# Stage ends and opening of a six-stage transformer kernel: earlier transposes, a direct high part, and a moved ada row

### Which function is being tuned?

```python
def modulate(x, shift, scale):
    return x * (1 + scale[:, None, :]) + shift[:, None, :]

def swiglu(x, w_gate, w_up, w_down):
    return (jax.nn.silu(x @ w_gate) * (x @ w_up)) @ w_down

# first block: mods = silu(c) @ w_ada + b_ada
n = modulate(rmsnorm(h, g_pre[l, 0]), shift(0), scale(0))
f = swiglu(n, w_ffn_gate[l, 0], w_ffn_up[l, 0], w_ffn_down[l, 0])
h = h + 0.5 * gate(0) * rmsnorm(f, g_post[l, 0])
...
# second block, which has no norm after a stage
h = modulate_2(rms_norm(x, ffn1_norm[l]), sh1, sc1)
x = x + 0.5 * g1[:, None, :] * swiglu_2(h, ffn1_w_gate[l], ffn1_w_up[l], ffn1_w_down[l])
...
return rms_norm(x, final_norm)
```

### What does the change do?

- The first pair of tile 0 is transposed twice, the second copy into another PSUM bank. ScalarE makes the high part of that pair straight from PSUM with shift and scale; VectorE makes both columns of the pair's `nT` from the first copy, once the next pair's transposes are done, for the low part.
- At the ends of F0, F1 and F2 the first 512 columns of the next piece's high part are copied ahead of the last hidden chunk, and VectorE makes that piece's whole low part before it gates tile 0. Before, the low part was cut at column 1408 and finished between the residual and tile 1's gating.
- Tile 1's first gating waits for ScalarE's square of that bank; before, ScalarE's square waited for the gating.
- At the ends of F2 and M2 the transposes of the next stage's tile 0 are issued ahead of the last three products of tile 1.
- In the opening one of the ada rows of the second half moves from TensorE to VectorE, the other row sums on TensorE are spread one to a block, the last row and the fold follow block 12 instead of block 9, and five idle products ahead of F0 go.

```diff
-        ON_DVE = [[0, 1, 2, 3, 4, 5, 6], [0, 1, 4, 5, 6]]
-        ON_PE = [[7], [2, 3, 7]]
+        ON_DVE = [[0, 1, 2, 3, 4, 5, 6], [0, 1, 3, 4, 5, 6]]
+        ON_PE = [[7], [2, 7]]
+        TURNED_EARLY = ["M2", "F3"]
+        NEXT_B = ["F0", "F1", "F2"]
...
-        ON_ACT = [(0, 0, 0), (0, 1, 0), (0, 1, 1), (1, 0, 0), (1, 0, 1), (1, 1, 0), (1, 1, 1)]
+        ON_ACT = [(0, 1, 0), (0, 1, 1), (1, 0, 0), (1, 0, 1), (1, 1, 0), (1, 1, 1)]
...
+        def turned_twice(f, t, pair):
+
+            return f != "F0" and (t, pair) == (0, 0)
+
+        def second_at(i):
+
+            return ps[:, 1, i * P:(i + 1) * P]
...
             def norm_hi(f, t, pairs):
...
+                    if turned_twice(f, t, j):
+                        act.wait_ge(n_tr, pair_count(f, t, j))
+                        for k in range(2):
+                            last = act.activation(nT_hi[:, k, cols], second_at(k), ACT.Identity,
+                                                  scale=mod_col[:, NORM[f], 0, k:k + 1], bias=mod_col[:, NORM[f], 1, k:k + 1])
+                        last.then_inc(n_hi, 1)
+                        continue
...
             def output_squares(stage, t):
...
-                    if t and n == 0:
-                        act.wait_ge(gated_first, STAGES.index(stage) + 1)
-                    else:
-                        output_ready(act, stage, t, n)
+                    output_ready(act, stage, t, n)
...
+                if next_b:
+                    s, use = next_b
+                    act.wait_ge(raw_loaded[s], use * 32 + 32)
+                    act.wait_ge(w_used[s], use)
+                    copy(hi(s)[:, 0:HI_CUT], raw(s)[:, 0:HI_CUT]).then_inc(first_hi, 1)
                 act.wait_ge(h_ready, NC * (FFN.index(f) + 1))
                 for j in range(2):
                     copy(nT_hi[:, j, :], h_act[:, j, :]).then_inc(ht_hi, 1)
                 if next_b:
-                    split_hi(*next_b, n)
+                    copy(hi(s)[:, HI_CUT:PIECE], raw(s)[:, HI_CUT:PIECE]).then_inc(hi_ready[s], 1)
...
             def norm_cols(f, t, pair):
 
                 cols = mod_col[:, NORM[f]]
-                dve.wait_ge(n_tr, pair_count(f, t, pair))
+                dve.wait_ge(n_tr, pair_count(f, t, pair + 1 if turned_twice(f, t, pair) else pair))
...
             def gated(stage, t, n):
 
-                if stage in POST and (t, n) != (1, 0):
+                if stage in POST:
                     dve.wait_ge(fsq_done, 4 * POST[stage] + 2 * t + n + 1)
...
             def boundary(stage, next_b=None):
 
                 f = AFTER[stage]
-                if next_b:
+                if stage in NEXT_B:
+                    s, use = next_b
+                    dve.wait_ge(first_hi, len(OPENERS) + NEXT_B.index(stage) + 1)
+                    dve.tensor_tensor(lo(s)[:, 0:HI_CUT], raw(s)[:, 0:HI_CUT], hi(s)[:, 0:HI_CUT].bitcast(F32), ALU.subtract)
+                    dve.wait_ge(hi_ready[s], use + 1)
+                    lo_rest(s, HI_CUT)
+                elif next_b:
                     lo_begin(*next_b, LO_CUT)
                 residual(stage)
-                if next_b:
+                if stage in ("M1", "M2"):
                     lo_rest(next_b[0], LO_CUT)
...
+                    if turned_twice(f, t, pair):
+                        for k in range(2):
+                            last = pe.transpose(second_at(k), y_row[:, 0, k * P:(k + 1) * P], ident[:])
+                        last.then_inc(n_tr, 1)
...
             def last_tile(pieces, turn):
...
                         for j in range(2):
+                            if turn and n and is_last and j == 1:
+                                turn()
                             last = down_tile(s, xh, xl, 1, j, n, False, is_last and j == 1)
...
-                    for _ in range(2 if i < 6 else 1):
-                        next(early, None)
-                    if i == 9:
+                    next(early, None)
+                    if i == 12:
...
-            spin(5)
             ffn("F0")
...
+                    if t and n:
+                        row_group(s, banks[n], NB, None, 4, tiles=(t,), ks=range(3))
+                        norm_transposes("F3", 0)
+                        row_group(s, banks[n], NB, None, 4, stop=True, tiles=(t,), ks=[3]).then_inc(w_used[s], 1)
+                        continue
```

More of the change, by code:

```diff
@@ L24 @@
 LO_CUT = 1408
+HI_CUT = 512
 OUT_CUT = 704
@@ L424, in norm_at @@
         def norm_at(f, t, pair, i):
-            if f != "F0" and (t, pair, i) == (0, 0, 1):
-                return ps[:, 1, 0:P]
             at = (2 * (pair % 2) if f == "F0" else 0) + i
             return ps[:, norm_bank(f, t, pair), at * P:(at + 1) * P]
+        def turned_twice(f, t, pair):
+            return f != "F0" and (t, pair) == (0, 0)
+        def second_at(i):
+            return ps[:, 1, i * P:(i + 1) * P]
         def wait(e, s, v):
@@ L1274, in norm_lo @@
                 dve.wait_ge(n_hi, pair_count(f, t, pair))
+                if turned_twice(f, t, pair):
+                    cols_ready(dve, f, t, pair)
                 dve.tensor_tensor(nT_lo[:, k, c], nT[:, k, c], nT_hi[:, k, c].bitcast(F32), ALU.subtract).then_inc(n_lo, 1)
@@ L1972, in norm_transposes @@
                         last = pe.transpose(norm_at(f, t, pair, i), y_row[:, t, k * P:(k + 1) * P], ident[:])
-                    last.then_inc(n_tr, 1)
+                    if not turned_twice(f, t, pair):
+                        last.then_inc(n_tr, 1)
             def norm_waits(first_norm, tiles, kk):
@@ L2066, in downs, with last_downs @@
                 last.then_inc(w_used[s], 1)
-            def last_downs(f):
+            def last_downs(f, turn=None):
                 i = FFN.index(f) * NC
@@ L2073, in last_downs @@
                     if t:
-                        last_tile(((s0, use0), (s1, use1)))
+                        last_tile(((s0, use0), (s1, use1)), turn)
                         return
@@ L2087, in last_downs, with last_tile @@
                         last.then_inc(out_bank, 1)
-            def last_tile(pieces):
+            def last_tile(pieces, turn):
                 for n in range(2):
@@ L2116, in first_rows @@
                 for t in range(T):
-                    if t == 0:
+                    if t == 0 and f not in TURNED_EARLY:
                         norm_transposes(f, t)
@@ L2249, in ffn @@
                 body(f, NC - 1, first=lambda: sum_folds(f))
-                last_downs(f)
+                last_downs(f, (lambda: norm_transposes("M2", 0)) if AFTER[f] in TURNED_EARLY else None)
             def spin(n):
```

### What does the profiler show before the change?

How to read it: one execution, slowest core, us unless ns; L and a number is a source line. 1 busy time by engine, 2 the same in 40 slices (tenths; PEclk the granted TensorE clock), 3 DMA queues, 4 the chain that set the end, 5 groups by cost and what they waited for, 6 DMA issues and landing times.

```text
span 1085.2 us, 16391 instructions
## 1 busy us (share of the span) xinstructions
PE 1066.1 (98%) x6226; PEld 934.8 (86%) x6226; DVE 853.9 (79%) x939; ACT 548.9 (51%) x669; POOL 48.5 (4%) x78
## 2 busy tenths in 40 slices
PE   7999999999999999999999999999999999999997
PEld 6999999889988788888978888898887778888886
DVE  6889888778887888888778988877876787666665
ACT  4444343564765754444564444445654456444452
POOL 1000000111220100000010000000100000000001
PEclk9999999999999999999999999999999999999999
DMA  9999998467424599997579999844562536666651
GB/s 337 384 405 389 389 402 270 140 160 227 138 79 155 194 343 311 316 319 235 189 248 358 337 367 344 275 171 136 180 209 102 194 117 231 229 215 232 215 175 59
DMA packets 147205, 265.28 MB, mean 244 GB/s; under 512 B 9833, under 2 KB 104534, under 8 KB 142038
## 3 DMA queue, kind: packets, MB, share of 16 engines
q1 hardware_dynamic: 145440, 261.30, 70.1%
q0 software_dynamic: 1056, 3.17, 0.9%
q10 hardware_dynamic: 662, 0.16, 0.1%
HBM read 263.34 MB, written 1.27 MB: 244 GB/s over the span
## 4 chain that ended last, share of the span: by engine, by line
PE 90%; DVE 4%; ACT 2%; issue 1%; POOL 1%; DMA 0%; POOLq 0%; SPq 0%; DVEq 0%; ACTq 0%
PE ps L2021 18%; PE ps L1952 12%; PE ps L1953 11%; PE ps L1954 11%; PE ps L2027 10%; PE ps L2002 7%; PE ps L2004 6%; PE ps L2005 6%; PE ps L2178 1%; PE ps L2256 1%; ACT w_hi L851 1%; PE ps L2551 1%; DVE x_res L1422 1%; PE ps L2161 1%; DVE nT L1268 1%
## 5 line engine op out<-in xcount | busy, mean ns | idle before, releaser
L851 ACT ACTIVATE w_hi<-w_raw 128x2048 fp32r<-128x2048 f32 (+3 forms) x172 | 317.9, 1854 | 255.3 <-PE ps L1954 93.6
L1245 DVE TENSOR_TENSOR w_lo<-w_raw,w_hi 128x2048 fp32r<-128x2048 f32 (+1 forms) x160 | 360.3, 2254 | 101.3 <-ACT w_hi L851 100.4
L2021 PE MATMUL ps<-nT_both,w_hi 128*128 128x512 f32 x864 | 210.8, 391 | 0.0
L2021 PEld LDWEIGHTS ps<-nT_both,w_hi 128*128 128x128 f32 x864 | 158.8, 188 | 30.7
L2002 PE MATMUL ps<-nT_both,w_hi 128*128 128x256 f32 x576 | 164.8, 286 | 0.0
L2005 PE MATMUL ps<-nT_both,w_lo 128*128 128x256 f32 x576 | 163.1, 283 | 0.0
L2004 PE MATMUL ps<-nT_both,w_hi 128*128 128x256 f32 x576 | 163.1, 283 | 0.0
L1337 DVE SCALAR_TENSOR_TENSOR arena<-arena,c_act 128x3072 f32<-128x3072 f32 (+2 forms) x49 | 129.4, 2651 | 0.0
L1952 PE MATMUL ps<-w_hi,hT_hi 128*128 128x512 f32 x320 | 125.1, 391 | 0.0
L1953 PE MATMUL ps<-w_lo,hT_hi 128*128 128x512 f32 x320 | 125.1, 391 | 0.0
L1954 PE MATMUL ps<-w_hi,hT_lo 128*128 128x512 f32 x320 | 124.6, 389 | 0.0
(11 more groups left out here) (326 smaller groups left out, 1269.1 us busy)
## 6 DMA issues: line engine op xcount, KB each, us to landing
arena<-in_w_ada SPq DMA_DIRECT2D x16, 1536.0 KB, 10.7
arena<-in_ada_w SPq DMA_DIRECT2D x16, 1536.0 KB, 8.3
w_raw<-in_w_in SPq DMA_DIRECT2D x44, 512.0 KB, 4.6
w_raw<-in_ffn_w_down SPq DMA_DIRECT2D x44, 512.0 KB, 4.1
w_raw<-in_w_ffn_down SPq DMA_DIRECT2D x42, 512.0 KB, 4.8
w_raw<-in_ffn_w_gate SPq DMA_DIRECT2D x42, 512.0 KB, 4.2
w_raw<-in_ffn_w_up SPq DMA_DIRECT2D x42, 512.0 KB, 5.1
w_raw<-in_w_ffn_gate SPq DMA_DIRECT2D x41, 512.0 KB, 6.9
```

Source lines behind the costliest of these rows:

```text
L851: copy = lambda o, i: act.activation(o, i, ACT.Copy)
L1245: dve.tensor_tensor(lo(s, n), raw(s, n), hi(s, n).bitcast(F32), ALU.subtract).then_inc(lo_ready[s], 1)
L2021: pe.matmul(ps[:, i, :], hi(s)[:, cols], nT_both[:, 4 * half + k].rearrange("p a n -> p (a n)"), start=(half == 0 and k == 0), stop=False, ...
```

### What were the times without the change?

| | |
|---|---|
| time, median of 3 runs | 1088.76 us (1086.9 to 1089.09) |
| profiled execution, its own time | 1086.96 us |
| profiled execution, span | 1085.2 us |
| TensorE (PE) busy | 1066.1 us, 98% |
| VectorE (DVE) busy | 853.9 us, 79% |
| ScalarE (ACT) busy | 548.9 us, 51% |
| GpSimd (POOL) busy | 48.5 us, 4% |
| chain that ended last | PE 90%, DVE 4%, ACT 2%, issue 1%, POOL 1% |
| mean granted TensorE clock | 0.997 |

### What happened to the run time?

The edit hardly moved the run time (+0.44%).

The changed kernel takes 1092.31 us (median of 6 runs, 1091.92 to 1092.47) against 1087.1 us for the kernel before in the same comparison: ratio 1.0044, 95% interval 1.0034 to 1.0055. By the ratio it is slower by about 4.8 us, by the medians by 5.2 us. (The 1088.76 us of the page before are the median of three of these six runs of the kernel before, 1086.9, 1088.76 and 1089.09 us.) The profiled executions went from a span of 1085.2 to 1090.6 us, 5.4 us more. The mean granted TensorE clock went from 0.997 to 0.995; about 2 of the 5.4 us lie behind that small number.

The account below looks back on a forecast made before the run. TensorE, busy 98% of the span, was taken as the bound, so the change acts only in the opening and at stage ends; 3.0 + 0.3 - 0.3 - 1.4 = +1.6 us gave 1090.3 us, range 1086.4 to 1092.6 us.

Parts of the forecast that it names:

- the three outcomes named: Whole kernel's time against the kernel before: faster by over 0.2% 0.22, within 0.2% 0.42, slower 0.36.
- The ends of F0, M1 and F1: Stage ends: VectorE's delay makes TensorE products that already wait for the third pair about 1.0 us later, +3.0 us in all.
- it stands still for 0.53 us until the second pair is transposed: Ends of F0, M1, F1: VectorE's first column waits for the second pair's transposes, about 0.45 us.
- it makes two columns: Ends of F0, M1, F1: VectorE makes two columns where it made one, about 0.33 us more.
- the gating that waits for ScalarE's square: Ends of F0, M1, F1: second tile's first gating waits for ScalarE's square, so VectorE reaches the norm row 0.27 us later.
- The low part of the next piece, made ahead of the gating: Stage ends F0, M1, F1: it frees VectorE before a point where it waits anyway; no separate size given.
- The direct high part from PSUM: Ends of F0, M1, F1: making the high part straight from PSUM saves only about 0.1 us.
- The strongest way to the other side: ScalarE's earlier squares and direct high part release TensorE; ends give back about 0.5 us each, 1085.0 us; no own chance.
- The ends of F2 and M2: Transposes start before the last three products, but VectorE's second column and wait eat most: about +0.3 and -0.3 us.
- The opening: Before F0: one ada row moves from TensorE to VectorE and the idle products go: -1.4 us.
- the fold of the row sums: Opening: it comes about 1.0 us earlier, the moved row filling VectorE's wait of 1.00 us for its next row.

### Why was the forecast right at the stage ends, and where its opening term failed?

The forecast was slower by 1.6 us, 1090.3 us, with 1086.4 to 1092.6 us as the range. The changed kernel took 1092.31 us, at the upper edge of the range; it is slower by 4.8 us by the ratio, three times the forecast. That the time came out as near as it did was partly luck: it was counted from 1088.76 us, the median of three runs, and in the comparison the kernel before took 1087.1 us. The likeliest of the three outcomes named, a change within 0.2% (0.42), did not come; it was slower by 0.44%, and slower by over 0.2% had been given 0.36. There were two causes, and only one had been seen.

**The ends of F0, M1 and F1: forecast +1.0 us each, measured +0.95, +0.93 and +0.99 us.** This was right in place and size. VectorE is the engine that releases the next stage, and the change gave it more to do there: at the end of F1 it stands still for 0.53 us until the second pair is transposed (forecast 0.45), and it makes two columns (0.73 us) where it made one (0.41 us; forecast 0.33 us more). With the first pair transposed only once, and everything else of the change kept, the three ends lost only 0.08, 0.22 and 0.04 us, and the kernel took 1088.91 us, 3.4 us less. This is the main cause of the slowdown, and it is shown. One part was mis-sized: the gating that waits for ScalarE's square was put at 0.27 us an end (its own terms add up to 0.30); with that order alone undone, 0.09 to 0.15 us an end came back. The parts were off in opposite directions, so their sum came out closer than they did. The low part of the next piece, made ahead of the gating, was put at nothing; no run tests it alone, but with the pair transposed once and this low part still made ahead, no end was more than 0.22 us from the kernel before.

**The direct high part from PSUM: forecast to save about 0.1 us.** The strongest way to the other side was that it would release TensorE and shorten the ends by 0.5 us each. It did release TensorE's first products: their wait over all ends went from 1.3 to 0.1 us. But the next products need the low part, which is VectorE's, and their wait went from none to 1.7 us, so nothing was won. No run times the direct high part alone.

**The ends of F2 and M2: forecast +0.3 and -0.3 us, measured +0.27 and +0.09 us.** The transposes ahead of the last three products do close the gap before the new stage (0.39 us at the end of F2). But the first low-part products then wait 0.42 us (F2) and 0.44 us (M2) for VectorE, so what TensorE gained it gives back four products later, and the gain forecast at M2 did not come. With the first pair transposed once, M2's end is 0.22 us shorter than before.

**The opening: forecast -1.4 us, measured +2.1 us.** This step failed, in two places. First, the fold of the row sums was to come 1.0 us earlier, because the row that left TensorE would fill a wait of 1.00 us on VectorE. It did fill it, but the fourth row made that stretch of VectorE's chain 5.45 us instead of 4.06 us; and the sum left out that the fold also moved behind three more column blocks on TensorE. In the profiled changed kernel the fold landed at 38.21 us against 38.15 us before. That execution was late: VectorE's row sums started at 29.18 us there and at 28.55 us before. In the three other profiles that have the same rows and fold (the changed kernel with the pair transposed once, with the order of square and gating undone, or with the five idle products back) the fold landed at 37.60 to 37.75 us. So about half of the 1.0 us came, and the first rows of the second half started at 40.53 to 40.70 us (41.16 us in the changed kernel), against 41.08 us before.

Second, and this is what cost the time, the clock was not in the sum at all. The granted clock, whole until then, fell to its half level, 1.2 GHz, at about 39.4 us (0.86 over 38 to 40 us, 0.50 over 40 to 46 us): 0.59 over 38 to 46 us, against 1.00 before. The second half's 512-column products on high weights took 541 ns instead of 402 ns, and TensorE needed 10.79 us from the start of these rows to the row transposes instead of 8.76 us: 2.0 us. With TensorE's two waits there filled by other idle products the clock of this stretch was whole (1.00), and it took 8.72 us. Ahead of the fall TensorE had done sixteen passes of one-column products in 1.95 us, waited 0.62 us for VectorE, and begun the three column blocks; a wait of 1.21 us came behind it. The Trainium skill, page "TensorE: Matmul & The Clock Gate", section "HAM oscillation — how this bites in real kernels", tells of a kernel whose TensorE waits for data after each group of products and starts the next group at the half clock. The trace agrees only in part: the second half's rows do start at the half clock behind the wait of 1.21 us, but the clock had fallen before that wait began.

With the old opening put back and the rest of the change kept, the kernel took 1090.37 us, 1.9 us less by the medians. The mean clocks fit this reading. Of 50 runs with the old opening (40 of the kernel before, 10 of the changed kernel with it put back), 39 have a mean clock of 0.997 or more; of 25 runs with the new one (the changed kernel, and the two with only a stage-end edit) none has. And the kernel before itself, in the four runs where its clock was 0.994 or 0.995, took 1089.05 us, 2.1 us more than in those with 0.997 or more (1086.9 us). Not all runs fit. Three of the ten with the old opening put back took 1094.0 to 1094.1 us at 0.992 or 0.993, above the changed kernel, and single runs of the kernel before took 1090.66 us (0.993) and 1092.06 us (0.992); none of these was profiled, so what they lost, and where, stays open. In the changed kernel the mean clock went from 0.992 to 0.995 while the time stayed within 0.6 us, so the mean alone does not give the time.

So the 5.4 us of span are about 2.9 us at the ends of F0, M1 and F1, 0.4 us at those of F2 and M2, and 2.1 us in the opening, nearly all of it clock. What stays open is what exactly triggers the longer half clock: with only the five idle products back all five runs had the low mean clock, with the row and the fold back in their old places and the idle products left out four of six, with both waits filled by other idle products half of ten; only the old opening as a whole mostly avoids it. The eight profiles show one regularity, which no run tests by itself: in the three where the half clock ended soonest (0.83 and 0.84 over 20 to 30 us, 0.79 over 38 to 46 us) TensorE stood still for less than 0.2 us at a time inside it, in the five where it went on (0.57 to 0.59 over 38 to 46 us, 0.66 over 20 to 30 us) it stood still for 0.72 to 1.39 us inside it.

### What carries over to other kernels?

At a stage end, find the engine that releases the next stage and count what a change adds to its queue: TensorE's wait for the first high parts fell by 1.2 us over five ends and nothing was won, because VectorE, which makes the low part, was sent to wait (0.53 us at the end of F1) and given 0.3 us more work. Moving work off TensorE is no gain in itself where TensorE then waits for the engine that took it over; the wait may cost nothing (here the next rows started within 0.1 us of their old time) and the clock of the products behind it may still cost 2 us, so look at the granted clock of the stretch after every such move. Idle products that look like waste may help to hold the clock, though here neither they nor the old row order did it alone: take such parts out one at a time, over several runs, and compare the mean clock as well as the time.

### What did the runs show of the hardware that was not expected?

The half clock moved without an edit near it. With TensorE's later waits filled, it left 38 to 46 us and came at 20 to 30 us (0.66), although the code up to 36 us was that of the changed kernel, which in its profiled execution had the whole clock there (1.00). So from one execution it can't be said which place is to blame.

The clock fell without a wait, too. With the old opening put back it fell at about 38.5 us (0.79 over 38 to 46 us), although TensorE counts as busy for all of 36 to 46 us there. In each of the eight profiles the opening has two stretches of sixteen to eighteen passes of one-column products, and the clock fell 0.3 to 1.8 us behind the end of one of them, in no profile behind both.

The price depends on what lies under the half clock: in the kernel before it fell into 20 to 30 us (0.83 on average), where five idle products took a good part of it, and in the kernel with the old opening put back it fell on column products (0.79 over 38 to 46 us) and the row transposes came 0.31 us later than before; on the second half's first rows it cost 2.0 us.
